# Which landing each narrow weight tile waits for at the end of a decoder layer's load stream

## The chip, the cores and the metric

The kernel runs on the 8 cores of one Trainium2 chip, all with the same program and different data, in one launch. The metric is device time in microseconds (us) of the slowest core. Before the change the median of 2 runs is 220.24 us (219.97 and 220.5).

## The reference, cut to what matters

One decoder layer on x of 256 tokens by 1024, float32, batch 1. Its parts, in order:

- an adaLN modulation vector, `mod = silu(c) @ ada_w + ada_b`, split into six;
- RMSNorm, modulation, and a sparse-attention mixer (compressed, selected and sliding-window branches with gates, 16 heads of 64), a gated residual add;
- RMSNorm, modulation, and the SwiGLU channel mixer, a gated residual add. This last step is where the change lies:

```python
def swiglu(h, w_gate, w_up, w_down):
    return (jax.nn.silu(h @ w_gate) * (h @ w_up)) @ w_down
x = x + g_f * swiglu(modulate(rms_norm(x, norm_ffn_w), sh_f, sc_f), w_gate, w_up, w_down)
```

The hidden width is 2816. `w_down` is 2816 x 1024.

## The kernel before, in words

**Work per core.** Four groups of two cores share the 256 tokens, 64 tokens to a group. The two cores of a group each compute one half of the 1024 output columns. The hidden width is cut in two column halves that sit beside each other on the 128 rows, so it has 11 blocks of 128 (`NFB`), each used in two halves: 22 chunks of the down projection.

**The stream.** Every weight of a core lies in one HBM tensor, `stream`, in the order in which `stream_plan` (line 66) lists the tiles. There are 74 tiles. 63 are wide, 128 x 2048 float32 or 1 MB; one is 128 x 384; and the last ten, named "down_end", are narrow, 128 x 512 or 256 KB. SP alone issues them all (lines 301 to 315), in that order, into a ring of 14 slots in SBUF. Each slot has its own semaphore, which rises by 16 with each landing. The plan ends so: gate2 and up2 (three tiles each, the last round of gate and up), "down" 1 and 2 (wide), "down_end" 0 to 9 (narrow). One wide down tile holds four of the 22 chunks, a narrow one holds one; "down" 0 is placed ahead of gate2.

**What an issue waits for.** Two things. First, that the tile 14 places back, which lies in the same slot, has been used (lines 303 to 310). Second, for the tiles of the last part only, that an earlier tile has landed: `landed_first(n)` (line 98) gives the number of that tile, and SP waits for its semaphore (line 313). For gate2, up2 and the last two wide down tiles it is the tile three places back. For the narrow tiles it is the expression that the change edits. SP handles nothing else between these issues; after the last it waits for the output and writes it.

**TensorE at the end.** `half_round` multiplies gate2 and up2, `turn_act` transposes the last activation, and then the loop at the end of the tensor block calls `down` for the two wide and the ten narrow tiles. `down` waits for the tile's landing and issues, for each chunk, two matmuls of 256 columns into bank 7; the profile has four records for a chunk. VectorE then multiplies by the gate, adds the residual (lines 741 and 742), and SP writes the result.

Of the kernel before, what the change touches and what calls it, by code (L numbers as in the profile page):

```python
# [98 lines left out]
def landed_first(n):  # L99

    name, j, _ = PLAN[n]
    if name == "down_end":
        return n - (j + 3 if j < 4 else j + 2 if j < 7 else j + 1 if j == 7 else 7 if j == 8 else 6)
    return n - 3 if name in ("gate2", "up2") or name == "down" and j else None


# [18 lines left out]
def trunk_kernel(nc, dram):  # L125
    with ExitStack() as ctx:
# [170 lines left out]
        @block.sync  # L297
        def _(sp):
            sp.dma_start(x_nat[:, 0, :], dram["x_nat"][0:P, :]).then_inc(x_in[0], 16)
            for n, (name, j, width) in enumerate(PLAN):  # L300
                if n >= NSLOT:

                    before = PLAN[n - NSLOT][0:2]
                    if before[0] == "v":
                        sp.wait_ge(v_used, before[1] + 1)
                    elif before[0] in MODS:
                        sp.wait_ge(mod_used, MOD_AT[before] + 1)
                    else:
                        sp.wait_ge(used, USED_AT[before] + 1)
                if landed_first(n) is not None:  # L310

                    m = landed_first(n)
                    sp.wait_ge(slot_in[m % NSLOT], 16 * (m // NSLOT + 1))
                at = STREAM_AT[n]
                sp.dma_start(ring[:, n % NSLOT, 0:width], dram["stream"][:, at:at + width]).then_inc(slot_in[n % NSLOT], 16)
            sp.wait_ge(out_ready, 1)
            sp.dma_start(dram["result"], out_sb[:]).then_inc(out_done, 16)
            sp.wait_ge(out_done, 16)
# [822 lines left out]
```

## Time and profile before

| | us |
|---|---|
| median of 2 runs | 220.24 |
| the profiled execution's own time | 219.92 |
| its span, core 1, the slowest | 218.2 |
| spans of the eight cores | 217.0 to 218.2 |
| TensorE matmuls busy, core 1 | 170.9 (78%) |
| VectorE busy | 103.1 (47%) |
| ScalarE, GpSimd busy | 38.6 and 29.4 |
| narrow tiles, issue to landing, median | 6.6 |

The span is from the first to the last instruction of a core; the rest of the execution's time lies around it. Times inside the span count from its start. "PEld" is the weight load that goes ahead of a matmul, "SPq" the issues of SP. In an instruction row the first number is the start, the second the length, both in us, and a number in brackets is the engine's idle time just before, with what ended it.

### The profile page before, as it was taken

To read this page: it belongs to the slowest core of one execution; us is meant where nothing else is said; L and a number is where in the kernel's file an instruction comes from. 1 tells how busy PE (TensorE), PEld (TensorE's weight loads), DVE (VectorE), ACT (ScalarE), POOL (GpSimd) and SP (SyncE) were. 2 spreads that over 40 slices of the span, in tenths; PEclk is the share of its full clock that TensorE was granted. 3 is DMA by queue.
4 is the path that set the end of the run, shared out by engine and by line. 5 is a ranking of instruction groups with operands and counts; after the bars stand their busy time and mean duration, and the time that the engine had idled before them with its cause. 6 is when DMAs were issued, how large, how long until landed. Compare 5 with 4: busy or idle time off the path is not lost.

```text
span 218.2 us, 2017 instructions; the slowest of 8 cores (217.0 to 218.2 us)
## 1 busy us (share of the span) xinstructions
PE 170.9 (78%) x717; PEld 76.2 (35%) x717; DVE 103.1 (47%) x228; ACT 38.6 (18%) x99; POOL 29.4 (13%) x52
## 2 busy tenths in 40 slices
PE   0339999999999559595756992999599977696894
PEld 0104444444434159443234431333232223132451
DVE  0238839184599867569998964103800101010101
ACT  2220000000042101354879011110000200010000
POOL 7039000009914130000000001000000000000000
PEclk9996999999999967979699987688758888888888
DMA  5999999999999999999999999999999999999991
GB/s 136 279 340 330 339 320 353 330 339 344 338 341 342 329 344 333 342 339 321 335 338 335 318 327 348 333 348 339 350 335 357 339 341 333 330 329 332 313 317 47
DMA packets 11242, 70.31 MB, mean 322 GB/s; under 512 B 1248, under 2 KB 1632, under 8 KB 3168
## 3 DMA queue, kind: packets, MB, share of 16 engines
q1 hardware_dynamic: 10944, 69.54, 94.9%
q10 hardware_dynamic: 288, 0.65, 1.0%
q8 instruction: 5, 0.08, 0.1%
q14 instruction: 5, 0.04, 0.1%
HBM read 70.05 MB, written 0.13 MB: 322 GB/s over the span
## 4 chain that ended last, share of the span: by engine, by line
PE 36%; issue 25%; DMA 24%; DVE 9%; POOL 4%; ACT 0%; POOLq 0%; DVEq 0%; SPq 0%
DMA ring<-stream 24%; PE bank L781 17%; PE bank L757 11%; PE bank L855 3%; DVE blocks L605 3%; DVE ring L551 2%; POOL root L359 2%; PE bank L792 1%; DVE hT L580 1%; PE bank L775 1%; PE bank L876 1%; DVE var L590 1%; DVE k_nat L611 1%; PE bank L865 0%; DVE xn L542 0%
## 5 line engine op out<-in xcount | busy, mean ns | idle before, releaser
L551 DVE CUSTOM_DVE_ANT_0 ring<-ring,c_all,small 128x1024 f32<-128x1024 f32 x44 | 55.1, 1289 | 27.7 <-DMA ring<-stream 27.6
L757 PE MATMUL bank<-ring,h2T 128*64 128x512 f32 (+1 forms) x192 | 51.9, 695 | 7.2 <-DMA ring<-stream 6.6
L781 PE MATMUL bank<-ring,hT 128*128 128x512 f32 x96 | 42.4, 592 | 0.0
L757 PEld LDWEIGHTS bank<-ring,h2T 128*64 128x64 f32 x192 | 15.6, 163 | 40.2 <-issue 25.4
L781 PEld LDWEIGHTS bank<-ring,hT 128*128 128x128 f32 x96 | 17.7, 190 | 19.6 <-issue 19.6
L359 POOL TENSOR_TENSOR root<-var,minus_half 128x2 f32<-128x2 f32 (+4 forms) x5 | 6.4, 1277 | 76.7 <-DVE var L713 42.7
L757 PE MATMUL bank<-ring,actT 128*64 128x256 f32 x88 | 12.7, 445 | 0.8 <-DVE act_f L735 0.8
L730 DVE SCALAR_TENSOR_TENSOR sg<-th,bank 128x512 f32<-128x512 f32 (+1 forms) x3 | 1.9, 641 | 23.7 <-ACT th L504 23.7
L379 POOL TENSOR_SCALAR bias<-dist,small 128x256 f32<-128x256 f32 x8 | 9.3, 1168 | 26.9 <-PE bank L775 26.9
L504 ACT ACTIVATE th<-bank 128x512 f32<-128x512 f32 (+1 forms) x3 | 1.7, 562 | 54.2 <-PE bank L757 54.2
L898 PE MATMUL bank<-kT,qz 128*128 128x512 f32 x16 | 10.6, 774 | 0.9 <-DVE negmax L665 0.9
L735 DVE SCALAR_TENSOR_TENSOR act_f<-sg,bank 128x512 f32<-128x512 f32 (+1 forms) x3 | 1.9, 643 | 19.2 <-PE bank L757 19.2
L764 PE MATMUL bank<-c_diag,ones 128*128 128x512 f32 x4 | 3.8, 1094 | 9.3 <-DVE c_diag L532 9.3
L855 PE MATMUL bank<-ring,blocks 128*64 128x128 f32 x64 | 6.7, 402 | 5.0 <-DVE blocks L605 5.0
L445 ACT ACTIVATE prob<-prob,negmax 128x256 f32<-128x256 f32 x16 | 8.0, 498 | 9.1 <-DVE negmax L665 9.0
L409 ACT ACTIVATE kcv<-bank 128x1024 f32<-128x1024 f32 x2 | 1.9, 1022 | 40.6 <-PE bank L781 40.6
L757 PEld LDWEIGHTS bank<-ring,actT 128*64 128x64 f32 x88 | 6.6, 154 | 7.2 <-DMA ring<-stream 2.5
L855 PEld LDWEIGHTS bank<-ring,blocks 128*64 128x64 f32 x64 | 6.4, 217 | 5.9 <-DVE blocks L605 5.9
L909 PE MATMUL bank<-ident,prob 128*128 128x128 f32 x32 | 5.4, 295 | 3.6 <-ACT pt L458 3.5
L605 DVE TENSOR_TENSOR blocks<-bank,small 64x512 f32<-64x512 f32 (+1 forms) x8 | 7.8, 976 | 0.2
L757 PE MATMUL bank<-ring,oT 128*64 128x512 f32 x32 | 7.8, 634 | 0.0
L757 PE MATMUL bank<-ring,hT 128*64 128x512 f32 x32 | 7.5, 602 | 0.0
(164 smaller groups left out, 149.1 us busy)
## 6 DMA issues: line engine op xcount, KB each, us to landing
ring<-stream SPq DMA_DIRECT2D x63, 1024.0 KB, 27.3
ring<-stream SPq DMA_DIRECT2D x10, 256.0 KB, 6.6
x_nat<-x_nat SPq DMA_DIRECT2D x1, 512.0 KB, 5.9
x_nat<-x_nat ACTq DMA_DIRECT2D x1, 512.0 KB, 11.9
ring<-stream SPq DMA_DIRECT2D x1, 192.0 KB, 26.8
result<-out_sb SPq DMA_DIRECT2D x1, 128.0 KB, 1.7
small<-small ACTq DMA_DIRECT2D x1, 121.0 KB, 6.3
```

The lines of the kernel that those rows point to most:

```text
L359: g.tensor_tensor(root[0:parts, w], var[0:parts, w], minus_half[0:parts, 0:w.stop - w.start], ALU.pow).then_inc(root_ready, 1)
L379: g.tensor_scalar(bias[:, m, :], dist[:], slope, None, ALU.mult)
L445: s.activation(prob[:, m % 4, br, :], prob[:, m % 4, br, :], ACT.Exp, bias=negmax[:, m, br:br + 1], scale=-1.0, accum_out=den[:, m, br:br ...
L551: ins = v.tensor_tensor_reduce(part, part, c_all[:], 1.0, small[:, bias_at + a:bias_at + a + 1], ALU.mult, ALU.add, out[:, a:a + 1])
L580: last = v.tensor_scalar(hT[:, j, SEQ:SEQ + 2 * TQ].rearrange("p (a n) -> p a n", a=2), spread(bank[TURN_BANK[0]][:, at_col:at_col + TQ], ...
L605: last = v.tensor_tensor(dst, src, spread(spread(pos, 1, count), 1, G), ALU.add)
L757: ins = t.matmul(out[TQ * ct:TQ * ct + TQ, 0:n], lhs, rhs[:, ct * n:(ct + 1) * n], start=first, stop=last)
L764: t.matmul(bank[half][:, :], ones[:], c_diag[:, 4 * half:4 * half + 4, :].rearrange("p k n -> p (k n)"), start=True, stop=True).then_inc(c ...
L781: last = t.matmul(bank[banks[tt]][:, :], hT[:, k, tt * P:(tt + 1) * P], w, start=(k == 0), stop=(k == KD - 1))
L855: ins = t.matmul(bank[5][TQ * kv:TQ * kv + TQ, 0:P], blocks[:, kv, l, :], w1[kv][:, l * P:(l + 1) * P], start=(l == 0), stop=(l == STRIDE ...
L898: t.matmul(bank[S_BANK[m % 2]][:, :], qz[:, hp, i, :], kT[:, i // 2].rearrange("p b n -> p (b n)"), start=True, stop=True).then_inc(s_read ...
L909: last = t.transpose(bank[PT_BANK[m % 2]][:, to:to + P], prob[:, m % 4, br, kt * P:(kt + 1) * P], ident[:])
```

## The change

One expression in `landed_first` is replaced. It gives, for narrow tile j with stream number n, the tile whose landing SP waits for before it issues n. Nothing else in the kernel differs.

```diff
--- before.py
+++ after.py
@@ -100,7 +100,7 @@
 
     name, j, _ = PLAN[n]
     if name == "down_end":
-        return n - (j + 3 if j < 4 else j + 2 if j < 7 else j + 1 if j == 7 else 7 if j == 8 else 6)
+        return n - (3 if j == 0 else j + 2 if j < 5 else 6 if j == 5 else 5)
     return n - 3 if name in ("gate2", "up2") or name == "down" and j else None
```

In places back from the tile itself, for j = 0 to 9:

| | 0 | 1 | 2 | 3 | 4 | 5 | 6 | 7 | 8 | 9 |
|---|---|---|---|---|---|---|---|---|---|---|
| before | 3 | 4 | 5 | 6 | 6 | 7 | 8 | 8 | 7 | 6 |
| after | 3 | 3 | 4 | 5 | 6 | 6 | 5 | 5 | 5 | 5 |

## Rows read from the trace of the kernel before

**Rows 1.** Spans of the cores, with each one's mean granted TensorE clock.

```profile
core 1: 218.2 us, clock 0.867
...
core 5: 217.0 us, clock 0.937
```

**Rows 2.** The page, core 1: a busy row and the stream's queue.

```profile
PE 170.9 (78%) x717; PEld 76.2 (35%) x717; DVE 103.1 (47%) x228; ACT 38.6 (18%) x99; POOL 29.4 (13%) x52
...
q1 hardware_dynamic: 10944, 69.54, 94.9%
```

**Rows 3.** Chain of waits, core 1, 200 us to the end: start, length, what.

```profile
200.81 2.62 PE bank L757 x12
...
204.74 10.33 PE bank L757 x72
...
215.62 0.42 DVE out_sb L742
```

**Rows 4.** The page, DMA issues: count, KB each, us from issue to landing.

```profile
result<-out_sb SPq DMA_DIRECT2D x1, 128.0 KB, 1.7
```

**Rows 5.** Weight loads in order of time, core 1; in brackets the idle time ahead and its releaser.

```profile
204.66 5.99 PEld L757 LDWEIGHTS bank<-ring,actT 128*64 128x64 f32 x48 [0.21 <-issue]
211.06 0.21 PEld L757 LDWEIGHTS bank<-ring,actT 128*64 128x64 f32 x4 [0.40 <-DMA ring<-stream]
211.69 0.22 PEld L757 LDWEIGHTS bank<-ring,actT 128*64 128x64 f32 x4 [0.42 <-DMA ring<-stream]
212.37 0.22 PEld L757 LDWEIGHTS bank<-ring,actT 128*64 128x64 f32 x4 [0.46 <-DMA ring<-stream]
213.02 0.22 PEld L757 LDWEIGHTS bank<-ring,actT 128*64 128x64 f32 x4 [0.44 <-DMA ring<-stream]
213.65 0.22 PEld L757 LDWEIGHTS bank<-ring,actT 128*64 128x64 f32 x4 [0.41 <-DMA ring<-stream]
214.28 0.22 PEld L757 LDWEIGHTS bank<-ring,actT 128*64 128x64 f32 x4 [0.42 <-DMA ring<-stream]
```

**Rows 6.** SP's narrow issues in order of time, core 1, from several short windows.

```profile
201.18 2.02 SPq L315 DMA_DIRECT2D ring<-stream  x4
...
203.58 0.33 SPq L315 DMA_DIRECT2D ring<-stream  x1
...
204.58 0.49 SPq L315 DMA_DIRECT2D ring<-stream  x1
...
206.39 0.33 SPq L315 DMA_DIRECT2D ring<-stream  x1
...
208.18 0.33 SPq L315 DMA_DIRECT2D ring<-stream  x1
...
210.04 0.33 SPq L315 DMA_DIRECT2D ring<-stream  x1
```

**Rows 7.** All engines at 187.7 us, core 1: one landing, two releases.

```profile
187.74 0.21 PEld L757 LDWEIGHTS bank<-ring,h2T 128*64 128x64 f32 x3 [1.97 <-DMA ring<-stream]
...
187.76 0.33 SPq L315 DMA_DIRECT2D ring<-stream  x1
```

**Rows 8.** Narrow tiles from issue to landing, 199 to 219 us: cores 1, 4, 0.

```profile
DMA to landing us min/median/max: 4.2/6.6/7.7
...
DMA to landing us min/median/max: 3.8/7.2/7.7
...
DMA to landing us min/median/max: 4.8/7.4/8.2
```

**Rows 9.** Windows, core 1: engines' busy time, granted clock, DMA share, GB/s.

```profile
208.00:210.00 2.00, 2.00 (x20) 1.23 (x18) 0.00 (x0) 0.00 (x0) 0.00 (x0) 0.81 1.03 293
210.00:212.00 2.00, 2.00 (x16) 0.89 (x14) 0.00 (x0) 0.00 (x0) 0.00 (x0) 0.81 0.99 330
212.00:213.00 1.00, 1.00 (x8) 0.22 (x4) 0.00 (x0) 0.00 (x0) 0.00 (x0) 0.81 0.88 313
213.00:214.00 1.00, 1.00 (x10) 0.43 (x8) 0.00 (x0) 0.00 (x0) 0.00 (x0) 0.81 0.18 68
```

## The prediction

> **What bounds the kernel now.** I read the spans of the eight cores first, then the page's busy shares and queue table, the chain of waits, SP's own issues, and the weight loads of the last 15 us. The cores end within 1.2 us of each other, core 1 last at 218.2 us [rows 1]. The program loads as one stream on one queue, which takes 94.9% of the DMA engines' time, while TensorE is busy for 78% of the span [rows 2]. So the kernel is bound by its weight stream, with a tail of compute after the last byte.
>
> The chain of waits shows how the two meet [rows 3]: the last gate/up weights release TensorE at 200.81, the last activation is multiplied and transposed, and from 204.74 it runs 72 matmul records of the down projection without a break in the chain. After that come two VectorE operations, the second at 215.62, and the result's transfer, 1.7 us from issue to landing [rows 3, 4]. The chain calls those 10.33 us TensorE work, but the weight loads say more [rows 5]: 48 loads (two wide tiles, 32; narrow tiles 0 to 3, 16) run from 204.66 to 211.06, 6.40 / 48 = 0.133 us apart, and then each of the tiles 4 to 9 (four loads each) is waited for, ended by "DMA ring". Their starts, 211.06, 211.69, 212.37, 213.02, 213.65 and 214.28, are therefore the landings, about 0.64 us apart, where TensorE alone would need 4 x 0.133 = 0.53 us. **The end is set by the landing of narrow tile 9, at 214.28.** All the change can do is move that landing and the five before it.
>
> When was each tile issued? The issues [rows 6]: tiles 0 to 3 from 201.18 in 2.02 us (which holds a last issue's own length), 4 to 6 from 203.58 to 204.58, 7 at 206.39, 8 at 208.18, 9 at 210.04. The wide tile ahead of "down" landed at 200.8 [rows 3]; SP's issue follows the landing that it waits for at once (one landing released TensorE at 187.74 and SP at 187.76 [rows 7]), so the wide down tiles landed at 203.5 and 206.3, tile 1 at 208.1 and tile 3 at 210.0 [rows 6]. Tile 0 alone came 0.4 us after its landing.
>
> **The change, wait by wait.** No transfer, byte, matmul or queue is added or removed; SP issues the same 10 narrow tiles in the same order, and nothing else is behind them on SP but the result, which can only go after 215.62 + 0.42 = 216.0 [rows 3]. Only the landing waited for changes. With N for tile 0, the old waits of tiles 0 to 9 are for N-3, N-3, N-3, N-3, N-2, N-2, N-2, N-1, N+1, N+3; the new are N-3, N-2, N-2, N-2, N-2, N-1, N+1, N+2, N+3, N+4. New issue times, by the landings above and 0.5 us between issues that wait for the same one (203.58 to 204.58 over two) [rows 6]:
> - Tile 0: 201.18, as before.
> - Tiles 1 to 4: 203.6, 204.1, 204.6, 205.1 (were about 201.7 to 203.58), later by 1.5 to 2 us.
> - Tile 5: 206.39 (was about 204.0). Tile 6: 208.18 (was 204.58). Tile 7 waits for tile 2, which landed between tiles 1 and 3, about 208.8: issue 208.9 (was 206.39). Tile 8: 210.04 (was 208.18). Tile 9 waits for tile 4, landed 211.06: issue 211.1 (was 210.04).
>
> Time left from the new issue to the old landing: tile 4 6.0 us, tile 5 5.3, tile 6 4.2, tile 7 4.1, tile 8 3.6, tile 9 3.2. Tile 1 has 208.1 - 203.6 = 4.5 and is covered besides: TensorE reaches tile 0 only at 204.66 + 32 x 0.133 = 208.9, tile 1 at 209.4, tile 3 at 210.5 [rows 5]. **What decides is whether 3.2 us suffice for tile 9 with four tiles ahead of it.**
>
> The trace of before has no transfer in that condition, so I bound its time. From below: the result, half as large and on an empty queue (it goes the other way, to HBM), lands in 1.7 us [rows 4]; another 128 KB at the tail's pace of 0.64 us per 256 KB is 0.3, so 2.0 us. From above: the shortest issue-to-landing of a streamed tile, 4.2 us on core 1, 3.8 on core 4 and 4.8 on core 0 [rows 8]. I take a value below 3.2, because core 1's 4.2 is mostly queue: tiles 4 to 9, six of them, landed after that issue, and 6 x 0.64 = 3.8 us is their turn. With one tile fewer ahead, 5 x 0.64 = 3.2 is again the turn, and the empty-queue price of 2.0 fits inside with 1.2 us to spare. Then tile 9 lands at 214.28 as before: **0.0 us**. If 4.2 were a real latency: 211.1 + 4.2 = 215.3, **+1.0 us**; with core 0's 4.8, **+1.6**.
>
> The other bound: a tile has landed only when the last of the 16 DMA engines is through with its part. The share of busy engines is 0.99 in 210 to 212, 0.88 in the next microsecond and 0.18 in the one after [rows 9]: most engines have finished about a microsecond before the last. A shorter queue holds the leading engines back, to the possible good of the laggard. But TensorE sits close behind: with no waits it would reach tile 9 at 211.0 + 5 x 0.53 = 213.7, against 214.28, so the gain cannot exceed **0.6 us**. I take nothing of it, since the last five landings already come at an even 0.63 to 0.68 us, which looks like one engine at its own pace and not one that is crowded out.
>
> Sum: 0.0 (delayed issues, covered by the tiles in flight) + 0.0 (engines evened) = 0.0. If that cover goes, +1.0 is exposed. TensorE is granted 0.81 throughout [rows 9] and no pause becomes longer, so nothing is put down for its clock. The profiled execution took 219.92 us for its span of 218.2, and the median is 220.24, 0.3 above it; I forecast the median: **220.2 us**.
>
> The Trainium skill ("DMA: Bandwidth & Descriptors", section "Anatomy of one DMA") puts a transfer at about 2.0 us fixed plus its bytes at 436 GB/s, which as an estimate is 2.6 us for a narrow tile; by that, tile 9 still fits into its 3.2 us and the sum stays at zero. It was fitted on GpSimd's path, and no run here shows it yet for a load.
>
> **The rivals.**
> - *Latency shows (slower, +1.0).* Place: tile 9's wait for tile 4. If a tile takes more than 3.2 us with four ahead of it, tile 9 lands late, TensorE idles before its last four matmuls, and all after it moves. Price: 0 at 3.2, +0.6 at core 4's 3.8, +1.0 at 4.2, +1.6 at 4.8; 221.2 us with 220.6 to 221.8. For it: no narrow tile has landed in less than 3.8 us. Against: all of those had at least five others to wait behind. The Trainium skill speaks for this one: the same page, "Latency and other measured facts", gives HBM access as 0.2 us on average and 2 us at high load, which on top of 2.6 would be some 4.4 us as an estimate, or +1.2; and its "Rules for kernel authors" want a DMA issued early and waited for late, the reverse of this edit.
> - *Engines are evened (faster, -0.6).* The leading engines idle, the slowest gets the room, landings 4 to 9 come earlier until TensorE's own pace holds them: 219.6 us. For it: SP's rows show jumps, tile 1 at 208.1 to tile 3 at 210.0 is 1.9 us for two tiles, where 1.3 would be the tail's pace; such a dip could shrink. Against: 293 to 330 GB/s with all engines busy in that stretch [rows 9], so it is the memory side that is slow.
> - *Latency shows twice (over 2% slower).* Tile 4 is issued 1.5 us later and tile 9 waits for it. If both took the median of 6.6 us seen now [rows 8], tile 9 would land at 205.1 + 6.6 + 0.1 + 6.6 = 218.4, +4.1 us; at 7.7, core 1's longest, 220.6, +6.3 us, 226.5 us. It passes 2% (4.4 us) at 6.8 us a tile. Against: those figures are queues of over 2 MB, which the change removes.
> - *It does not do what it says.* By the list of waits above only five of the ten (tiles 3 and 6 to 9) wait for the tile five places back, and with tiles 1 to 4 issued there are 1.5 to 2.25 MB out. So the queue is bounded at 1.25 MB only from tile 6 on, and little would come of it: 220.2.
>
> **How the numbers follow.** Forecast (no change, including the last rival) 0.72; latency shows 0.14; engines evened 0.12; twice 0.02. The likeliest is 220.2. Two executions and the profiled one lie between 219.92 and 220.50, so no change alone gives about 219.6 to 220.9. The range reaches from the gain bound less that spread's small half, 219.3, to the latency case, 221.3. Gains end at 0.6 us, 0.3%, so faster by over 2% (about what a measurement of this kernel can tell from no change) gets 0.01, and slower by over 2% 0.02.
>
> **What would show it.** In the profile after: SP issues tiles 1 to 4 from 203.5, tile 9 about 1 us later than now; its issue-to-landing falls to about 3.2 us; the last loads still start 0.64 us apart and the last at about 214.3. A gap of over 0.7 us ahead of tile 9's loads would mean latency; landings less than 0.6 us apart, evened engines. The prediction is wrong if the shortest issue-to-landing stays near 4.2 us, or if the wide tiles, which the edit leaves alone, land at other times.

## The result, and the profile after

The changed kernel takes 220.84 us in the median of 11 runs (220.49 to 222.18); the kernel before, over all its 10 runs, 219.49 us (219.26 to 220.5). The ratio is 1.0063 with a 95% interval of 1.0042 to 1.0083: **0.6% slower, about 1.4 us**, where no change was forecast. The loss is small, but the interval excludes 1, and the forecast had put the whole step at nothing.

The profiled execution after took 220.64 us; its spans run from 217.0 to 218.8 us, core 6 last (before: 217.0 to 218.2, core 1 last). On core 6 SP issues in the order, and behind the landings, that the prediction listed; the times are up to 1.3 us earlier than its list, since this core's wide tiles landed earlier than core 1's. First the start, then the length; the first row is tiles 1 to 4, the second tile 5, the last four are tiles 6 to 9.

```profile
203.12 1.75 SPq L315 DMA_DIRECT2D ring<-stream  x4
...
205.65 0.33 SPq L315 DMA_DIRECT2D ring<-stream  x1
...
206.88 0.33 SPq L315 DMA_DIRECT2D ring<-stream  x1
...
208.31 0.33 SPq L315 DMA_DIRECT2D ring<-stream  x1
...
209.73 0.33 SPq L315 DMA_DIRECT2D ring<-stream  x1
...
210.52 0.33 SPq L315 DMA_DIRECT2D ring<-stream  x1
```

Tile 9 is issued at 210.52; [rows 6] had it at 210.04 on core 1, and on core 6 before it was 209.25. What differs is when it lands. The weight loads of core 6 after, which answer to [rows 5]:

```profile
204.08 1.22 PEld L757 LDWEIGHTS bank<-ring,actT 128*64 128x64 f32 x10
205.63 3.37 PEld L757 LDWEIGHTS bank<-ring,actT 128*64 128x64 f32 x28 [0.34 <-DMA ring<-stream]
209.71 0.21 PEld L757 LDWEIGHTS bank<-ring,actT 128*64 128x64 f32 x4 [0.71 <-DMA ring<-stream]
210.50 0.21 PEld L757 LDWEIGHTS bank<-ring,actT 128*64 128x64 f32 x4 [0.57 <-DMA ring<-stream]
211.19 0.22 PEld L757 LDWEIGHTS bank<-ring,actT 128*64 128x64 f32 x4 [0.49 <-DMA ring<-stream]
211.77 0.22 PEld L757 LDWEIGHTS bank<-ring,actT 128*64 128x64 f32 x4 [0.36 <-DMA ring<-stream]
212.94 0.22 PEld L757 LDWEIGHTS bank<-ring,actT 128*64 128x64 f32 x4 [0.96 <-DMA ring<-stream]
214.26 0.22 PEld L757 LDWEIGHTS bank<-ring,actT 128*64 128x64 f32 x4 [1.10 <-DMA ring<-stream]
214.89 0.22 PEld L757 LDWEIGHTS bank<-ring,actT 128*64 128x64 f32 x4 [0.41 <-DMA ring<-stream]
```

The last seven groups are tiles 3 to 9. Tile 9 starts at 214.89, 0.6 us later than on the slowest core before. The pause ahead of tile 9 itself is the usual 0.41; the long ones (0.96 and 1.10) are ahead of tiles 7 and 8. So on this core the last tile is late because the tiles ahead of it are; nothing is added at its own place.

Where did the time go? The windows view for 204 to 212 us shows it best. Its last columns are the granted clock, the busy share of the 16 DMA engines and the GB/s that they moved. Before, cores 2 and 6:

```profile
core 2: us, PE busy (x) PEld busy (x) DVE busy (x) ACT busy (x) POOL busy (x), PEclk, DMA share, GB/s
204.00:212.00 8.00, 8.00 (x63) 4.52 (x60) 0.00 (x0) 0.49 (x1) 0.00 (x0) 0.81 0.98 322
...
core 6: us, PE busy (x) PEld busy (x) DVE busy (x) ACT busy (x) POOL busy (x), PEclk, DMA share, GB/s
204.00:212.00 8.00, 6.71 (x54) 2.95 (x50) 0.00 (x0) 0.00 (x0) 0.00 (x0) 1.00 0.97 315
```

After, the same cores:

```profile
core 2: us, PE busy (x) PEld busy (x) DVE busy (x) ACT busy (x) POOL busy (x), PEclk, DMA share, GB/s
204.00:212.00 8.00, 7.59 (x56) 3.62 (x51) 0.00 (x0) 0.00 (x0) 0.00 (x0) 0.81 1.00 269
...
core 6: us, PE busy (x) PEld busy (x) DVE busy (x) ACT busy (x) POOL busy (x), PEclk, DMA share, GB/s
204.00:212.00 8.00, 7.80 (x56) 3.85 (x54) 0.00 (x0) 0.10 (x1) 0.00 (x0) 0.81 0.97 256
```

Over the eight cores the mean falls from 312 GB/s (305 to 322) to 276 (256 to 293), and yet the engines count as busy: their share is 0.97 before and 0.98 after. TensorE's granted clock does not account for it: on core 6 it is 1.00 before and 0.81 after in these rows, on core 0 it is 0.81 and 1.00, and core 0's rate falls too, from 306 to 274 GB/s. **The same packets take longer.** Of the 1280 packets of 2 KB on each core, the middle one takes 84 ns in both kernels, but the mean goes from 101 to 114 ns: more of them take 0.15 us and more. Over 8 us, 36 GB/s less is 0.28 MB, or 0.9 us at the old rate. The page's GB/s row has it too, for the slowest core in slices of 5.5 us: its last but two and last but one values (about 202 to 213 us) are 313 and 317 before, in the first row, and 254 and 267 after, in the second.

```profile
GB/s 136 279 340 330 339 320 353 330 339 344 338 341 342 329 344 333 342 339 321 335 338 335 318 327 348 333 348 339 350 335 357 339 341 333 330 329 332 313 317 47
```

```profile
GB/s 189 276 317 337 347 332 352 335 352 334 352 343 343 327 347 340 309 329 325 344 334 347 338 346 344 349 326 350 341 337 353 343 306 335 320 340 337 254 267 51
```

Two more numbers put a size on it, and the second pulls the other way. Each tile lands in 16 parts, one for each DMA engine, and the trace has the time of each. From the mean of down 2's 16 landings to the mean of tile 9's, averaged over the cores, there are 8.10 us before and 9.28 after, 1.2 more. But the last part of tile 9 comes 1.03 us behind its mean before and 0.59 after: the engines finish closer together, which gives 0.4 us back. The net is 0.7 us, and the two profiled executions differ by as much (219.92 and 220.64). The medians differ by twice that; one profile of each kernel does not show the other half.

### The profile page after: what moved, and what is told of

Same layout as the page of the kernel before. It is cut to its first block, busy times and chain, and to the rows that moved or that the text cites. A ratio compares the mean times of both kernels' runs of the same rounds, so it can differ in the third digit from the quotient of the medians.

```text
span 218.8 us, 2017 instructions; the slowest of 8 cores (217.0 to 218.8 us)
## 1 busy us (share of the span) xinstructions
PE 174.2 (80%) x717; PEld 77.6 (35%) x717; DVE 103.2 (47%) x228; ACT 39.0 (18%) x99; POOL 28.9 (13%) x52
## 4 chain that ended last, share of the span: by engine, by line
DMA 30%; PE 30%; issue 25%; DVE 8%; POOL 4%; ACT 0%; SPq 0%; POOLq 0%; DVEq 0%
DMA ring<-stream 30%; PE bank L781 17%; PE bank L757 4%; PE bank L855 3%; DVE blocks L605 3%; DVE ring L551 2%; POOL root L359 2%; PE bank L792 2%; PE bank L775 1%; DVE hT L580 1%; PE bank L876 1%; DVE var L590 1%; DVE k_nat L611 1%; PE bank L977 1%; PE bank L865 0%
## 5 line engine op out<-in xcount | busy, mean ns | idle before, releaser
L757 PE MATMUL bank<-ring,h2T 128*64 128x512 f32 (+1 forms) x192 | 49.7, 669 | 7.2 <-DMA ring<-stream 6.6
L781 PE MATMUL bank<-ring,hT 128*128 128x512 f32 x96 | 43.9, 610 | 0.0
L757 PEld LDWEIGHTS bank<-ring,h2T 128*64 128x64 f32 x192 | 15.0, 157 | 38.7 <-issue 23.0
L781 PEld LDWEIGHTS bank<-ring,hT 128*128 128x128 f32 x96 | 18.4, 198 | 20.6 <-issue 20.6
L757 PE MATMUL bank<-ring,actT 128*64 128x256 f32 x88 | 13.3, 447 | 2.7 <-DVE act_f L735 1.5
L898 PE MATMUL bank<-kT,qz 128*128 128x512 f32 x16 | 11.8, 859 | 1.1 <-DVE negmax L665 1.1
L379 POOL TENSOR_SCALAR bias<-dist,small 128x256 f32<-128x256 f32 x8 | 8.3, 1036 | 29.8 <-PE bank L775 29.8
L665 DVE CUSTOM_DVE_ANT_0 prob<-bank,bias 128x256 f32<-128x256 f32 x16 | 6.2, 422 | 3.5 <-PE bank L898 3.4
L909 PE MATMUL bank<-ident,prob 128*128 128x128 f32 x32 | 4.7, 276 | 3.6 <-ACT pt L458 3.6
```

The source lines that it names most:

```text
L379: g.tensor_scalar(bias[:, m, :], dist[:], slope, None, ALU.mult)
L665: v.tensor_tensor_reduce(prob[:, m % 4, br, :], bank[S_BANK[m % 2]][:, br * SEQ:(br + 1) * SEQ], bias[:, m, :], 1.0, HUGE, ALU.add, ALU.mi ...
L757: ins = t.matmul(out[TQ * ct:TQ * ct + TQ, 0:n], lhs, rhs[:, ct * n:(ct + 1) * n], start=first, stop=last)
L781: last = t.matmul(bank[banks[tt]][:, :], hT[:, k, tt * P:(tt + 1) * P], w, start=(k == 0), stop=(k == KD - 1))
L898: t.matmul(bank[S_BANK[m % 2]][:, :], qz[:, hp, i, :], kT[:, i // 2].rearrange("p b n -> p (b n)"), start=True, stop=True).then_inc(s_read ...
L909: last = t.transpose(bank[PT_BANK[m % 2]][:, to:to + P], prob[:, m % 4, br, kt * P:(kt + 1) * P], ident[:])
```

## The experiments

They came in four sets (e1 to e4, e5 to e8, e9 to e12, e13). Each set was timed against the kernel before on one chip, another chip for each set, so a ratio compares like with like. The trace columns do so less strictly: each kernel has one profile, and that of before was taken ahead of the four sets. After the theories of the first set (A, memory; B, latency; C, evening) others were formed as these fell: D, F and G, told in the expectations. In the tables, "GB/s" is the mean over the cores of the windows row 204 to 212, "packet" the mean of the 2 KB packets, "travel" the time from down 2's mean landing to tile 9's, and "uneven" the last part of tile 9 behind its mean.

**The change again, and its two parts.** Each is one line in `landed_first`, in place of the old line for "down_end":

```diff
+        return n - (3 if j == 0 else j + 2 if j < 5 else 6 if j == 5 else 5)      # e1, the change
+        return None                                                               # e2
+        return n - (3 if j == 0 else j + 2 if j < 5 else (6, 8, 8, 7, 6)[j - 5])  # e3, tiles 1 to 5
+        return n - (j + 3 if j < 4 else j + 2 if j < 6 else 5)                    # e4, tiles 6 to 9
```

> The changed kernel itself, beside the partial versions. Both theories: 1.004 to 1.008 of before (+0.9 to +1.8 us). Theory A (memory): with fewer bytes in flight every narrow tile's packets are served more slowly, so the stretch from 204 to 214 us shows all engines busy at 250 to 300 GB/s. Theory B (latency): the issue of the last tiles comes too late, so the landings slip at tiles 6 to 9 only.

> Narrow tiles wait for no landing, only for their slot. Theory A: the deepest queue, so at least the rate of before, 320 to 340 GB/s in the narrow stretch: ratio 0.996 to 1.000. Theory B: no issue is late, ratio 1.000. A third theory C (evening): a limit is of use because it holds leading DMA engines back; without one, the slowest engine falls behind and the ratio is 1.002 to 1.006.

> The new waits of tiles 1 to 5 alone; tiles 6 to 9 wait as before. Theory A: part of the loss, about half by the bytes out while these are in flight: 1.002 to 1.004. Theory B: 1.000, since these tiles have over 4 us to land.

> The new waits of tiles 6 to 9 alone (the tile five places back); tiles 0 to 5 wait as before. Theory A: the other half, 1.002 to 1.004. Theory B: all of the loss, 1.005 to 1.008.

| | ratio to before (95%) | GB/s | packet, ns | travel, us | uneven, us |
|---|---|---|---|---|---|
| before | 1 | 312 | 101 | 8.10 | 1.03 |
| changed (first profile) | 1.0063 (1.0042 to 1.0083) | 276 | 114 | 9.28 | 0.59 |
| e1, changed again | 1.0046 (1.0026 to 1.0065) | 281 | 109 | 8.90 | 0.56 |
| e2, no waits | 1.0022 (1.0004 to 1.0041) | 318 | 99 | 7.85 | 1.11 |
| e3, tiles 1 to 5 | 1.0038 (1.0017 to 1.0058) | 269 | 113 | 9.29 | 0.60 |
| e4, tiles 6 to 9 | 1.0048 (1.0029 to 1.0067) | 279 | 109 | 9.32 | 0.72 |

The loss repeats. B expected nothing of e3, which lost 0.4%: it falls as the whole story. Either part costs about as much travel as both (1.2 us each; both together 1.2 and 0.8 in two profiles), so the parts do not add up; A had expected half the loss from each. The ratios alone could not tell this, as their intervals are 0.4% wide. Without waits the stream runs fastest, as A said, but A's ratio of 0.996 to 1.000 was missed: the kernel is 0.2% slower than before. C had the sign, but the unevenness is only 0.1 us larger than before, less than the 0.25 us that travel gained. So where that 0.2% lies stays open; the tile ahead of the narrow ones also landed 0.3 us later in this profile.

In e4 the narrow tiles do meet latency. On core 1 SP issues tile 6 at 208.79 and tile 9 at 210.73. The last three groups of weight loads are tiles 7, 8 and 9, and tile 8 is waited for 1.77 us:

```profile
212.88 0.22 PEld L757 LDWEIGHTS bank<-ring,actT 128*64 128x64 f32 x4 [0.65 <-DMA ring<-stream]
214.87 0.22 PEld L757 LDWEIGHTS bank<-ring,actT 128*64 128x64 f32 x4 [1.77 <-DMA ring<-stream]
215.48 0.22 PEld L757 LDWEIGHTS bank<-ring,actT 128*64 128x64 f32 x4 [0.39 <-DMA ring<-stream]
```

**Addresses, and shorter queues.** In e5 and e6 the narrow tiles come from an HBM tensor of their own, under the new and the old waits. In e7 the distance is one place less than in the change (two less for tiles 4 and 5). In e8 the wide tiles are limited.

```diff
+                source = dram["tail"][j * P:(j + 1) * P, :] if name == "down_end" else dram["stream"][:, at:at + width]  # e5, e6
+        return n - (2 if j == 0 else j + 1 if j < 3 else 4)                                                          # e7
+    return n - 2 if name in ("gate2", "up2") or name == "down" and j else None                                       # e8
```

> The new waits, and the ten narrow tiles lie in an HBM tensor of their own, each 256 KB in one piece, where before each row of a tile was 2 KB of a row of 539 KB. Same packets of 2 KB into SBUF. Theory A (bytes in flight): the packets stay as slow as in the changed kernel, 109 to 114 ns on average against 101 before, ratio 1.004 to 1.007. Theory D (addresses): DMA engines that are evened out read the same columns of far apart rows at once, and the memory serves that worse; in one piece the loss goes, packets at or under 101 ns, ratio 0.998 to 1.002.

> The old waits with the narrow tiles in one piece each. The control of the run before. Theory A: 1.000. Theory D: 0.996 to 1.000, as some of the loss is there before too.

> One step further than the change: distances 2, 2, 3, 4, then 4 to the end, 1 MB out. Theory A: the rate falls further, mean landing of down 2 to mean landing of the last tile 10 us and more against 8.1 before and 9.3 changed; ratio 1.008 to 1.015. Theory B (latency at the last tiles alone) 1.010 too, but with DMA engines visibly idle. Theory D: about as the change, 1.004 to 1.007, since the engines are evened already.

> The old waits for narrow tiles; gate2, up2 and the two wide down tiles wait for the tile two places back and not three, so 2 MB and not 3 are out. Theory A: the 8 KB packets of that stretch get longer too, 0.40 us or more on average against 0.384 to 0.395, and the wide tiles land over 3.2 us apart: 1.003 to 1.010. Theory D: the same direction but only if the engines get evened. If only the narrow tiles are sensitive: 1.000.

| | ratio (95%) | GB/s | packet, ns | travel, us | uneven, us |
|---|---|---|---|---|---|
| e5, one piece, new waits | 1.0050 (1.0025 to 1.0075) | 275 | 109 | 9.05 | 0.66 |
| e6, one piece, old waits | 1.0009 (0.9987 to 1.0031) | 307 | 97 | 7.81 | 1.10 |
| e7, four back | 1.0209 (1.0182 to 1.0236) | 192 | 124 | 12.99 | 0.73 |
| e8, wide tiles two back | 1.0188 (1.0157 to 1.0218) | 302 | 103 | 8.23 | 0.67 |

D falls: in one piece the tiles are as slow under the new waits, and e6 shows nothing that its interval could tell from before. One step further than the change costs 2.1%, more than the 0.8 to 1.5% that A had given. There the engines do run dry, and the slowest core, core 0, shows what a narrow tile takes when next to nothing is ahead of it. SP issues tile 1 at 206.66, the windows count engines nearly idle, then busy at half the rate, then at the full one, and TensorE gets the tile at 209.84:

```profile
206.66 0.33 SPq L315 DMA_DIRECT2D ring<-stream  x1
```

```profile
206.50:207.50 1.00, 0.86 (x8) 0.63 (x10) 0.00 (x0) 0.00 (x0) 0.00 (x0) 1.00 0.03 10
207.50:208.50 1.00, 1.00 (x13) 0.66 (x10) 0.00 (x0) 0.00 (x0) 0.00 (x0) 1.00 0.67 141
208.50:209.50 1.00, 0.52 (x6) 0.06 (x2) 0.00 (x0) 0.00 (x0) 0.00 (x0) 1.00 1.06 299
```

```profile
209.84 0.20 PEld L757 LDWEIGHTS bank<-ring,actT 128*64 128x64 f32 x4 [1.28 <-DMA ring<-stream]
```

That is 3.2 us from issue to use, 3.1 of them to the landing. The other cores' tile 1 is in the same condition and lands 2.6 to 3.3 us after its issue. The two ends are core 6 and core 2; tile 1 is the shortest of the tiles in each of these rows:

```profile
DMA to landing us min/median/max: 2.6/3.8/6.8
...
DMA to landing us min/median/max: 3.3/4.2/5.5
```

So a narrow tile needs **2.6 to 3.3 us on an empty queue, 2.9 in the mean of the eight cores**, where the prediction had bounded it from below by 2.0. The Trainium skill ("DMA: Bandwidth & Descriptors", "Anatomy of one DMA") would give 2.6 us as an estimate, from a fit on another path. The quickest of the eight cores agrees and the mean is 0.3 longer; the measurement decides.

e8 shows that the narrow tiles are not special. With the wide tiles two places back the same stretch, 180 to 200 us, moves 294 GB/s in the mean of the cores against 333, and the 8 KB packets average 0.42 us against 0.39. The engines are also idle more, a share of 0.94 against 0.99. Down 2's mean landing is 3.1 us later than before, so most of the 1.9% lies in the wide tiles; A had given at most 1.0%. Core 0 of e8, and behind it core 0 before:

```profile
180.00:200.00 20.00, 15.26 (x82) 6.08 (x80) 1.24 (x2) 1.09 (x2) 0.00 (x0) 0.91 0.97 288
```

```profile
180.00:200.00 20.00, 15.05 (x78) 5.85 (x78) 1.24 (x2) 1.09 (x2) 0.00 (x0) 0.81 1.00 334
```

e8 also speaks against evenness as the cause: its engines enter the narrow tiles closer together than before (the 16 landings of down 2 within 1.2 us, not 2.2), and under the old waits the packets are nearly as quick, 103 ns.

**Is it the issuing itself?** In the slow versions more DMAs are issued while narrow packets move. e9 and e10 add issues to the kernel without waits (the lines that set up `first`, `extra` and `extra_in` are left out below); e11 moves tile 9 alone; e12 issues all nine late, but in one burst.

```diff
+            waits = [first + d for d in (-2, -2, -2, -2, -1, 1, 2, 3, 4) for _ in range(1)]   # e9; e10 has range(2)
+            for n, m in enumerate(waits):
+                sp.wait_ge(slot_in[m % NSLOT], 16 * (m // NSLOT + 1))
+                sp.dma_start(extra[:, 2 * n:2 * n + 2], dram["small"][:, 2 * n:2 * n + 2]).then_inc(extra_in, 16)
+            sp.wait_ge(extra_in, 16 * len(waits))
+        return n - (j + 3 if j < 4 else j + 2 if j < 7 else j + 1 if j == 7 else 7 if j == 8 else 5)   # e11
+        return n - (3 if j == 0 else j + 2)                                                            # e12
```

> Narrow tiles wait for no landing, and SP issues nine more DMAs of 128 rows of 8 bytes at the moments at which the changed kernel issues tiles 1 to 9. Work added, nothing left out. Theory F (issues collide): a DMA issued while narrow packets move slows them, as each brings 128 descriptors; then packets average 109 ns or more against 98.6 without the extra issues, and the ratio to before is 1.005 to 1.008. Theory A (too little queued for the DMA engines): packets stay at 98 to 101 ns and the ratio at the 1.002 of the kernel without waits.

> The same with two extra DMAs at each moment, eighteen. Theory F: twice the effect, packets of 118 ns and more, 1.010 or more. Theory A: still 98 to 102 ns, 1.002 to 1.003.

> The old waits, and only tile 9 waits five places back in place of six. Theory B, the rival of the prediction at its own place: all of the loss, 1.004 to 1.008. Theory A: little, 1.000 to 1.002, since one issue of ten is late by about 1 us.

> Tiles 1 to 9 all wait for down 1 alone, so nine issues fall behind 203.5 as in the changed kernel, but one after the other, 0.5 us apart, and the queue fills up to 2.25 MB again. Theory F: as many issues among narrow packets, so 1.004 to 1.007. Theory A: the queue is short only for the first of them, 1.000 to 1.002, packets 98 to 103 ns.

| | ratio (95%) | GB/s | packet, ns | travel, us | uneven, us |
|---|---|---|---|---|---|
| e9, nine extra issues | 1.0020 (1.0004 to 1.0037) | 312 | 99 | 7.87 | 1.42 |
| e10, eighteen | 1.0088 (1.0069 to 1.0108) | 311 | 99 | 7.96 | 1.20 |
| e11, tile 9 five back | 0.9996 (0.9980 to 1.0011) | 306 | 101 | 8.53 | 0.74 |
| e12, burst | 1.0034 (1.0012 to 1.0056) | 273 | 110 | 9.04 | 0.67 |

F falls with e9 and e10, for issues of 128 short rows: packets stay at 99 ns, and e9 costs what e2 costs. The 0.9% of e10 is no price of issuing; it comes from the wait that the experiment puts ahead of the result. On core 4, the slowest, the output is ready at 216.2, and SP holds the result back until the extra transfers have landed, 2.4 us:

```profile
SPq L325 <- DMA extra<-small: 2.4, 1, 2.4
```

e11 is the prediction's rival at its own place, the wait of tile 9 for tile 4. It costs nothing that can be measured: tile 9's parts land later on average, but close together, and its last part hardly later (travel +0.4, uneven -0.3).

e12 went against A as I had stated it (1.0034 and packets of 110 ns, where A had at most 1.002 and 103 ns). The queue is refilled to over 1 MB within microseconds, and still packets are slow, at first. Core 5, the slowest, issues nine tiles from 204.58 on:

```profile
204.58 4.71 SPq L315 DMA_DIRECT2D ring<-stream  x9
```

```profile
206.00:208.00 2.00, 2.00 (x20) 1.20 (x18) 0.00 (x0) 0.00 (x0) 0.00 (x0) 1.00 0.82 178
208.00:210.00 2.00, 1.95 (x19) 1.01 (x14) 0.00 (x0) 0.00 (x0) 0.00 (x0) 1.00 0.96 238
210.00:212.00 2.00, 1.31 (x8) 0.39 (x8) 0.00 (x0) 0.00 (x0) 0.00 (x0) 1.00 0.94 310
212.00:214.00 2.00, 1.89 (x12) 0.59 (x12) 0.00 (x0) 0.00 (x0) 0.00 (x0) 1.00 1.05 405
```

The rate is 178 GB/s, then 238, 310 and 405 (the last while other cores are finishing). That suggests that what counts is not how much lies in the queue now, but how long ago the tile at its head was issued. That is theory G, the **lead**: the time from a tile's issue to the mean landing of the tile ahead of it, when the engines come to it. Over the fifteen profiles (before, changed and the thirteen experiments; eight cores; tiles 0 to 8), worked out from the landing times, "us a tile" being the time from the mean landing of the tile ahead to its own:

| lead, us | under 1.5 | 1.5 to 2 | 2 to 2.5 | 2.5 to 3 | 3 to 4 | 4 to 5 | 5 to 6 | over 6 |
|---|---|---|---|---|---|---|---|---|
| us a tile | 1.90 | 1.18 | 1.10 | 0.94 | 0.89 | 0.83 | 0.79 | 0.81 |
| tiles | 24 | 28 | 79 | 119 | 189 | 183 | 196 | 262 |

Of the 24 tiles under 1.5 us, 18 are from e7, where the engines had run dry, so that column holds idle time too. Before, the leads of tiles 0 to 7 average 4.4 to 5.7 us, and only the last two have 3.2 and 2.4. After, tiles 1 to 9 have 2.3 to 3.7.

The landing times also tell lead from queue length. At equal lead a longer queue is no faster: with a lead of 3 to 4 us a tile takes 0.90 us where three narrow tiles are issued and not begun, 0.95 with five and 1.06 with six (65, 14 and 12 tiles). But lead alone does not give the price. Tile 0 takes 0.94 us in e2 with a lead of 7.5, and tile 5 takes 0.95 in e12 with 4.4, where tile 7 took 0.73 before with the same 4.4.

The last run was made to test G on a new kernel.

**Six places back.**

```diff
+        return n - (j + 3 if j < 4 else 6 if j == 4 else 7 if j == 5 else 6)   # e13
```

> As the late part alone (tiles 0 to 5 wait as before), but tiles 6 to 9 wait six places back, not five. Theory G, formed from the runs so far: what a narrow tile costs depends on its lead, the time from its issue to the mean landing of the tile ahead of it; over the profiles taken, a lead of 5 us and more goes with 0.80 us a tile, 4 to 5 with 0.83, 3 to 4 with 0.89, 2 to 3 with 1.0, and less with 1.2. Tiles 6 to 9 get leads of 2.3 to 3.5 us here, where the late part had 1.4 to 2.8 and before 5.7 to 2.4: 0.9 to 1.0 us each, so tile 9's mean landing is 0.6 us behind before, half of it given back by the DMA engines ending closer together; ratio 1.001 to 1.003, and less than the 1.0048 of the late part. If instead each late issue costs the same whatever its lead, 1.004 to 1.005 as the late part.

The ratio is 1.0007 (0.9985 to 1.0029), with 300 GB/s, packets of 104 ns, travel 8.47 us, uneven 0.60. Tiles 6 to 9 have leads of 2.3 to 2.9 us and take 0.92, 0.90, 1.11 and 0.86 us each, where e4, with 1.4 to 2.8, took 1.35, 1.14, 1.10 and 0.94. The price lies between before and e4, as G expected, and the same number of late issues at a fixed price each is out (1.004 to 1.005, above the interval). The size was less than G's 1.001 to 1.003, which the interval does not exclude; tile 9's mean landing came 0.4 us behind before where 0.6 was forecast. No kernel here beats the one before.

## Why the prediction was wrong, point by point

- **What bounds the kernel: right.** The landings of the last narrow tiles set the end before and after; the landings that moved lie between 203 and 215 us.
- **The new issue times: right in what each waits for.** On core 6 each follows the landing that the prediction named (203.12 for tile 1, 205.65 for 5, 206.88 for 6, 210.52 for 9), though not at the times of its list. Tile 9's time to landing was to fall to 3.2 us. It was 4.3 on core 6 and 4.0 to 5.0 over the cores. The shortest of any narrow tile is 3.7 to 4.3 us by core after, 3.8 to 4.8 before: it stayed near 4.2, which the prediction had named as a sign that it is wrong.
- **"The cover": the step that failed.** The term "0.0 us, delayed issues, covered by the tiles in flight" took a tile as covered when its issue plus an assumed duration came before its old landing. That asks whether an engine waits for work. It does not ask how fast the work is done when it comes soon after its issue. It gave tile 9 with four tiles ahead 3.2 us, five turns at the old pace of 0.64, and the runs showed 4.3. Tiles 1 to 9 got leads of 2.3 to 3.7 us, and each took about 0.95 us from mean landing to mean landing, not 0.79. Tile 0 was 0.2 us quicker than before, so travel grew by 1.2 us, of which 0.4 came back. The windows of before held the number against which this shows, 293 to 330 GB/s at a share near 1 [rows 9]; I read the share as a full engine.
- **The lower bound of 2.0 us: too low.** It was built from a write of half the size. A narrow load on an empty queue took 2.6 to 3.3 us in e7, 2.9 in the mean, so of the 1.2 us to spare 0.3 were there.
- **"Latency shows", 0.14: right sign and size (+1.0, measured about +1.4), wrong place.** At tile 9's wait alone the price is nil (e11); the early tiles alone, which that rival called safe, cost 0.4% (e3). The Trainium skill's remark on the same page ("Latency and other measured facts"), up to 2 us of HBM access at high load, points the way that the runs went; none of them measures the access by itself. The estimate of 4.4 us in the prediction set those 2 us on top of 2.6, but by that remark the access is the main part of the 2.0 us that the 2.6 already holds, so part of it was counted twice.
- **"Engines are evened", 0.12: the mechanism is there,** as 1.03 to 0.59 us of unevenness, but the stream loses more than twice that, so its sign was wrong.
- **"Latency shows twice": the size that it gave, over 2%, needs a queue one tile shorter** (e7, 1.021).
- The range of 219.3 to 221.3 does hold 220.84, which is in part luck: the base of 220.2 was 0.7 above what more runs of before gave, and that hid half of the loss. The interval of the ratio excludes 1.

What stays open: why packets are slower when they follow their issue by less than some 4 us. It is not the address layout (e5), not extra small issues (e9), hardly evenness (e8), and in the changed kernel hardly idle engines (share 0.98). That leads under 4 us cause it is supported by e12 and e13, and by the tiles of equal lead, but no run changed the lead alone, tiles of equal lead differ by 0.2 us, and the records of a packet do not tell what it waited for.

## What to carry to other kernels

When a stream of loads is the bound, count the lead of each transfer, from its issue to when the engines come to it, and not only whether it lands in time: here the full rate went with 4 to 5 us of lead or more, and with 2 to 4 us each transfer took 10 to 40% longer. A limit on what is in flight buys evener ends and pays in rate; one step tighter at the last transfer alone was free (e11), and along the tail it was not. Read GB/s beside the DMA busy share, since the share stayed at 0.97 to 0.98 while the rate fell by 11%.

## What the runs showed of the hardware

- A 256 KB load issued to nearly idle DMA engines, with seven other cores loading, lands 2.6 to 3.3 us later; its first packets start about 1 us after the issue, and on core 0 the next microsecond runs at half rate (e7). The 128 KB result needs 1.7 us [rows 4].
- The middle 2 KB packet takes 84 ns in every version; the mean, 97 to 124 ns, is set by some 5 to 12% of the packets, of 0.15 to 1.9 us. The 8 KB packets have 0.31 us in the middle and 0.39 in the mean, 0.42 in e8.
- Nine transfers of 1 KB each, in 128 rows of 8 bytes, issued into a busy stream cost nothing measurable against the same kernel without them (e9 1.0020, e2 1.0022). They queue with the rest: in e10 the median one landed 4.0 us after its issue.
- Rows of 2 KB at a pitch of 539 KB load no slower than 256 KB in one piece (e6, 1.0009, interval 0.9987 to 1.0031).
